# Encoder block on eight cores: sums of squares moved into the loops ahead of each norm, both rope tables built in one place

## Chip, cores and metric

The kernel runs on all 8 cores of one Trainium2 chip. Each core takes one half (1024 tokens) of one of four sequences and computes its part alone; two cores that share a sequence exchange nothing, so each also computes the keys and values of the other half. The metric is the device time in microseconds of the slowest core.

## The reference

One encoder block on x (4 x 2048 tokens, width 2048), each stage behind its own RMSNorm:

```python
h = x + 0.5 * swiglu1(rmsnorm(x))                 # d_ff 5632
h = h + mixer(rmsnorm(h))                         # one input projection -> pool | q | k | v;
                                                  # 12 rotary heads, 3 dilated windows; 4 pool groups; output projection
h = h + cross_attention(rmsnorm(h), rmsnorm(mem)) # 4 heads, 256 memory tokens
h = h + 0.5 * swiglu2(rmsnorm(h))
out = rmsnorm(h)

def rmsnorm(x, g):  return x * rsqrt(mean(x * x) + eps) * g
def rope(t, pos):   # t1*cos - t2*sin, t2*cos + t1*sin, with cos and sin of pos * inv_freq
```

## The kernel before

Activations lie transposed: 128 channels on the partitions, 16 channel chunks, 1024 tokens as two halves of 512 columns. `HB` is the residual in fp32, `XN` its normed copy in bf16.

**Order.** The program is one straight list. `Tr.op` records every instruction with the tiles that it reads and writes, and `flush` writes them engine by engine in program order, with semaphore waits for the recorded dependences. So each engine runs its own instructions strictly in the order in which the source lists them; an instruction that waits holds back all later ones of its engine. `T.barrier()` makes PE, ACT, DVE and SP wait for everything issued so far; POOL takes the same wait at its next instruction that is not a load of the shared weight slots `WFM` (five slots, prefetched across barriers).

**Stages.** FFN on the other half of the sequence (`ffn`), norm, keys and values of the other half (12 heads, written to DRAM), FFN on the core's own half, norm, own q, k, v with attention in the background, pool groups, output projection, norm, memory norm, memory keys and values, cross attention, second FFN, final norm and store.

**Norm** (`_rmsnorm`, from L239). Per half: for each of the 16 chunks ACT squares `HB` into one of two buffers (L249) and PE multiplies by a matrix of ones in fp32, accumulating the sum over all channels in one PSUM bank; ACT takes the square root (L252), DVE the reciprocal (L255, 512 columns), and 16 DVE instructions scale the chunks into `XN` (L257). `rmsnorm` ends with a barrier, so the first matmul behind it, and the FFN's first loads of the down weights `wd` on POOL with the `wfm` loads queued behind them, wait for both halves. In the trace one fp32 matmul counts as two MATMULs (two passes).

**FFN** (`ffn`). Eleven groups of four d_ff blocks: gate and up projections, then the down projection, 32 steps of four matmuls and one DVE addition into `HB` (L357), on two alternating PSUM banks.

**Projections** (`proj_fm`). One `WFM` load on POOL, then for each half 16 matmuls into one of two banks and an eviction function. Work put in `deferred` (the second stage of rope, a swap matmul in fp32 and three DVE instructions) and one or more items of `bg` (value transposes, attention closures) are issued behind the eviction.

**Rope tables** (`make_cs`, from L363). A load of the positions on SP, 25 DVE instructions, nearly all over 1024 columns, one ACT sine instruction (L396) for each. It is called once for the other half and once for the own half, each time with a barrier behind it. The load of the own half of x into `HB` is issued on SP directly ahead of the first call's load.

Of the kernel before, what the change touches and what calls it, by code (L numbers as in the profile page):

```python
# [6 lines left out]
F32 = mybir.dt.float32  # L7
# [6 lines left out]
NT = 1024  # L14
# [116 lines left out]
def build_nc():  # L131
# [57 lines left out]
    UPH = sb("UPH", [128, 4, 16], F32)  # L189
    es0 = ExitStack()  # L190
# [43 lines left out]
    def rmsnorm(src, ntok, gcol, dst, st_unused, tag, store=False):  # L234
        with ExitStack() as st:
            _rmsnorm(src, ntok, gcol, dst, st, tag, store)
            T.barrier()

    def _rmsnorm(src, ntok, gcol, dst, st, tag, store=False):  # L239
        SQ = [sb("sq%s%d" % (tag, i), [128, 512], F32, st) for i in range(2)]  # L240
        RS = sb("rs" + tag, [128, NT], F32, st)
        nh = (ntok + 511) // 512
        w = min(ntok, 512)
        for hf in range(nh):
            sl = slice(hf * 512, hf * 512 + w)
            bk = bank('M')
            for c in range(KC):
                q = SQ[c % 2]
                act(lambda q=q, c=c, sl=sl: nc.scalar.activation(out=q[:, 0:w], in_=src[:, c, sl], func=AF.Square),  # L249
                    [('h', tag, c, hf)], [('sq', tag, c % 2)])  # L250
                mm(PS[bk][:, 0:w], ONF[:], q[:, 0:w], c == 0, c == KC - 1, [('sq', tag, c % 2)], bk)
            act(lambda sl=sl, bk=bk: nc.scalar.activation(out=RS[:, sl], in_=PS[bk][:, 0:w], func=AF.Sqrt,  # L252
                                                          bias=EPSB[:], scale=1.0 / D),
                [('ps', bk)], [('rs', tag, hf)])
            dve(lambda sl=sl: nc.vector.reciprocal(out=RS[:, sl], in_=RS[:, sl]), [('rs', tag, hf)], [('rs', tag, hf)])  # L255
            for c in range(KC):
                dve(lambda c=c, sl=sl: nc.vector.scalar_tensor_tensor(  # L257
                    out=dst[:, c, sl], in0=src[:, c, sl], scalar=GN[:, gcol * KC + c:gcol * KC + c + 1],
                    in1=RS[:, sl], op0=ALU.mult, op1=ALU.mult),
                    [('h', tag, c, hf), ('rs', tag, hf)], [('xn', tag, hf)] + ([('h', tag, c, hf)] if dst is src else []))  # L260
# [6 lines left out]
    bg = []  # L267
    bg_rate = [1]

    def run_hooks():  # L270
        run = deferred[:]
        del deferred[:]
        for f in run:
            f()
        for _ in range(bg_rate[0]):
            if bg:
                bg.pop(0)()

    def drain_all():
        while deferred or bg:  # L280
            run = deferred[:]
            del deferred[:]
            for f in run:
                f()
            if bg:
                bg.pop(0)()

    def xnk(tag='main'):
        return lambda hf: [('xn', tag, hf)]

    def proj_fm(Wr, cb, nk, rhs_fn, widths, evac_fn, rhs_reads, cls='A'):
        slot = wfm_i[0] % NWFM
        wfm_i[0] += 1
        load('pool', WFM[slot][:, 0:nk, :], Wr[cb].rearrange("p (k c) -> p k c", c=128)[:, 0:nk, :], ('wfm', slot), [('wfm', slot)])
        for hf, w in enumerate(widths):
            bk = bank(cls)
            rr = rhs_reads(hf) if callable(rhs_reads) else rhs_reads
            for k in range(nk):
                mm(PS[bk][:, 0:w], WFM[slot][:, k, :], rhs_fn(k, hf), k == 0, k == nk - 1,
                   [('wfm', slot)] + rr, bk)  # L300
            prev = deferred[:]
            del deferred[:]
            evac_fn(hf, bk)
            new = deferred[:]
            del deferred[:]
            for f in prev:
                f()
            deferred.extend(new)
            for _ in range(bg_rate[0]):
                if bg:  # L310
                    bg.pop(0)()

    def ffn(Wgu, Wd, gcol, tag):
        with ExitStack() as st:
            rmsnorm(HB, NT, gcol, XN, st, 'main')
# [4 lines left out]
            for gi in range(NF // G):  # L320
# [40 lines left out]
            T.barrier()  # L361

    def make_cs(pos_ap, COS, SIN, st, tag):  # L363
        PI_ = sb("posi" + tag, [128, NT], I32, st)
        A = sb("ang" + tag, [128, NT], F32, st)
        Kf = sb("kf" + tag, [128, NT], F32, st)
        Ki = sb("ki" + tag, [128, NT], I32, st)
        R = sb("rr" + tag, [128, NT], F32, st)
        Mk = sb("mk" + tag, [128, NT], F32, st)
# [4 lines left out]
        for which, dst in ((0, SIN), (1, COS)):  # L374
# [21 lines left out]
            act(lambda dst=dst: nc.scalar.activation(out=dst[:], in_=R[:], func=AF.Sin), ['r'], [('cs', which)])  # L396
        dve(lambda: nc.vector.tensor_scalar(out=SIN[:], in0=SIN[:], scalar1=CST[:, 1:2], scalar2=None, op0=ALU.mult),
            [('cs', 0)], [('cs', 0)])

    def make_rope(COS, SIN, st, tag):  # L400
        QF = [sb("qf%s%d" % (tag, i), [128, 512], F32, st) for i in range(2)]
        T1 = [sb("t1%s%d" % (tag, i), [128, 512], F32, st) for i in range(2)]
        T2 = [sb("t2%s%d" % (tag, i), [128, 512], F32, st) for i in range(2)]
        ri = [0]

        def rope(bk, hf, dst, dst_key):
# [5 lines left out]
            def stage2():  # L412
# [3 lines left out]
                    [('qf', i), ('cs', 1)], [('t1', i)])  # L416
                dve(lambda: nc.vector.tensor_tensor(out=T2[i][:], in0=PS[b2][:], in1=SIN[:, sl], op=ALU.mult),  # L417
                    [('ps', b2), ('cs', 0)], [('t2', i)])
                dve(lambda: nc.vector.tensor_tensor(out=dst, in0=T1[i][:], in1=T2[i][:], op=ALU.add),
                    [('t1', i), ('t2', i)], [dst_key])  # L420
            deferred.append(stage2)
# [34 lines left out]
    ffn(w1gu, w1d, 0, 'f1o')  # L456
    with ExitStack() as st:
        rmsnorm(HB, NT, 1, XN, st, 'main')
# [3 lines left out]
        with ExitStack() as st2:  # L462
            make_cs(pos_oth, COS, SIN, st2, 'o')
            T.barrier()
# [6 lines left out]
        for hd in range(12):  # L471
            g = hd // 4
            i = hd % 2
            proj_fm(win1, 2 * hd, KC, xr, [512, 512],
                    lambda hf, bk, i=i: rope(bk, hf, KST[i][:, hf * 512:(hf + 1) * 512], ('kst', i, hf)),
                    xnk(), 'A')
# [5 lines left out]
            load('sp', scr_k[hd], KST[i][:], ('st', 'k', i), [('scrk', hd)], reads=[('kst', i, 0), ('kst', i, 1)])  # L482
# [7 lines left out]
            bg.append(vt_bg)  # L490
        for gpl in range(4):
# [10 lines left out]
    ffn(w1gu, w1d, 0, 'f1')  # L502
    with ExitStack() as st:
        rmsnorm(HB, NT, 1, XN, st, 'main')
        CCa = sb("cca", [128, 4, NT], BF16, st)
        with ExitStack() as sta:
            COS = sb("cos2", [128, NT], F32, sta)
            SIN = sb("sin2", [128, NT], F32, sta)
            with ExitStack() as st2:
                make_cs(pos_own, COS, SIN, st2, 'w')  # L510
                T.barrier()
            rope = make_rope(COS, SIN, sta, 'w')
# [129 lines left out]
        with ExitStack() as stp:  # L642
# [49 lines left out]
            for oc in range(KC):  # L692
                def ev_o(hf, bk, oc=oc):
                    sl = slice(hf * 512, (hf + 1) * 512)
                    dve(lambda: nc.vector.tensor_tensor(out=HB[:, oc, sl], in0=PS[bk][:], in1=HB[:, oc, sl], op=ALU.add),
                        [('ps', bk), ('h', 'main', oc, hf)], [('h', 'main', oc, hf)])
                proj_fm(wout, oc, 8, lambda k, hf: (CCp[:, k, hf * 512:(hf + 1) * 512] if k < 4
                                                    else CCa[:, k - 4, hf * 512:(hf + 1) * 512]),
                        [512, 512], ev_o, ['ccp', 'cca'], 'C')
# [4 lines left out]
    with ExitStack() as st:  # L704
        rmsnorm(HB, NT, 2, XN, st, 'main')
# [3 lines left out]
        with ExitStack() as st2:  # L709
# [3 lines left out]
            rmsnorm(MF, 256, 3, MN, st2, 'mem')  # L713
# [8 lines left out]
        for cb in range(KC):  # L722
            i = cb % 2

            def ev_cv(hf, bk, i=i, cb=cb):
# [10 lines left out]
                deferred.append(st2_)  # L736
# [46 lines left out]
        for hh in range(5):  # L783
# [10 lines left out]
            if hh >= 1:  # L794
                h0 = hh - 1
                for oc in range(KC):
                    def ev_co(hf, bk, oc=oc):
                        sl = slice(hf * 512, (hf + 1) * 512)
                        dve(lambda: nc.vector.tensor_tensor(out=HB[:, oc, sl], in0=PS[bk][:], in1=HB[:, oc, sl], op=ALU.add),  # L799
                            [('ps', bk), ('h', 'main', oc, hf)], [('h', 'main', oc, hf)])  # L800
                    proj_fm(wco, h0 * 16 + oc, 4, lambda k, hf, h0=h0: OCh[h0 % 2][:, k, hf * 512:(hf + 1) * 512],
# [136 lines left out]
```

How the kernel before makes its waits and increments, by code:

```python
    def flush(self):  # L100
        nc = self.nc
        for (idx, eng, fn, deps, dk) in self.ops:
            E = self.engs[eng]
            for t in deps:
                if t[0] == 'E':
                    sm = self.sem[t[1]]
                    v = self.milval[t[2]]
                else:
                    if t[1] not in self.dsem:
                        self.dsem[t[1]] = self.es.enter_context(nc.semaphore("d%d" % len(self.dsem)))
                    sm = self.dsem[t[1]]
                    v = t[2]
                if self.waited[eng].get(t[:2], 0) >= v:
                    continue
                E.wait_ge(sm, v)
                self.waited[eng][t[:2]] = v
            if fn is None:
                continue
            ins = fn()
            if dk is not None:
                if dk not in self.dsem:
                    self.dsem[dk] = self.es.enter_context(nc.semaphore("d%d" % len(self.dsem)))
                ins.then_inc(self.dsem[dk], 16)
            elif idx in self.mil:
                self.cnt[eng] += 1
                self.milval[idx] = self.cnt[eng]
                ins.then_inc(self.sem[eng], 1)
        self.ops = []
```

## Time and profile before

| | |
|---|---|
| runs shown | 4691.47 and 5016.97 us, median 4854.22 |
| the profiled execution | 4693.34 us |
| its span, slowest core (core 2) | 4691.8 us (cores: 4668.0 to 4691.8) |
| PE (matmul) busy | 4071.1 us, 87% |
| DVE, ACT, POOL busy | 34%, 11%, 7% |
| chain that ended last | PE 85%, DVE 6%, DMA 4%, issue 3%, ACT 1% |

The page gives the busy time of each engine, the span in slices, the DMA queues, the chain of work that ended last (followed back from the last instruction to what released it), the costliest groups by line, and the DMA issues. The timeline view lists instructions in order of time, with the idle time before each and what ended it. Because the helper `mm` records every matmul, all of them stand under L214 and all DMAs under L218; the names of the tiles tell them apart.

### The profile page before, as it was taken

Reading aid. Unit: us, or ns where it says so; the run is one execution under the profiler, and the core shown is the slowest. Engines: PE = TensorE matmul, PEld = TensorE weight load, DVE = VectorE, ACT = ScalarE, POOL = GpSimd, SP = SyncE. Lnnn points to the kernel's source line nnn. Section 1 sums busy time; section 2 is a strip of 40 time slices with the busy share of each in tenths; the row PEclk is TensorE's granted clock in tenths of the full one; section 3 lists DMA queues with packets and bytes.
Section 4 is the critical chain, followed back from the end, with each engine's and each line's share of the span. In section 5 each row is a group of like instructions: output and inputs, shape, how many; then the busy total and the mean of one; then the engine's idle time right before and its main releaser. Section 6 shows DMA issues by size and latency. Waiting matters only on the chain.

```text
span 4691.8 us, 49643 instructions; the slowest of 8 cores (4668.0 to 4691.8 us)
## 1 busy us (share of the span) xinstructions
PE 4071.1 (87%) x18130; PEld 1748.5 (37%) x18472; DVE 1596.9 (34%) x2276; ACT 532.9 (11%) x905; POOL 314.2 (7%) x597
## 2 busy tenths in 40 slices
PE   3999999993996999999995888566887799999996
PEld 1443444431442344344332444225332344344342
DVE  2233233234222332332335444340346222323324
ACT  2000000002121000000012222121102000000002
POOL 0000000000000000000000000001110000000000
PEclk8999999997998999999997999789999899999998
DMA  5543543532434335335321331228331544344331
GB/s 120 84 81 56 84 78 59 85 55 76 82 76 84 65 61 92 63 63 91 63 36 37 67 59 37 42 54 149 47 48 23 94 81 82 54 85 78 54 68 72
DMA packets 108154, 326.51 MB, mean 70 GB/s; under 512 B 11536, under 2 KB 22032, under 8 KB 107920
## 3 DMA queue, kind: packets, MB, share of 16 engines
q0 software_dynamic: 85776, 281.19, 35.5%
q1 hardware_dynamic: 22144, 42.13, 2.7%
q8 instruction: 156, 2.56, 0.2%
q14 instruction: 78, 0.64, 0.0%
HBM read 589.74 MB, written 14.68 MB: 129 GB/s over the span
## 4 chain that ended last, share of the span: by engine, by line
PE 85%; DVE 6%; DMA 4%; issue 3%; ACT 1%; DVEq 0%; SPq 0%; POOL 0%; ACTq 0%; POOLq 0%
PE ps L214 84%; DVE XN L257 2%; DMA wfm<-wcv 1%; DMA wfm<-w1gu 1%; DVE rd L772 1%; DMA posio<-pos_oth 1%; DVE rsmain L255 1%; DVE actb L343 0%; PE ps L443 0%; DMA HB<-xT_oth 0%; DMA wfm<-w2gu 0%; DMA wfm<-wck 0%; DVE HB L357 0%; DVE HB L257 0%; ACT pe L559 0%
## 5 line engine op out<-in xcount | busy, mean ns | idle before, releaser
L214 PE MATMUL ps<-XN,wfm 128*128 128x512 bf16 (+1 forms) x10901 | 2424.3, 381 | 269.3 <-ACT cos L396 121.0
L214 PEld LDWEIGHTS ps<-XN,wfm 128*128 128x128 bf16 x11136 | 1088.0, 99 | 1581.1 <-issue 331.3
L214 PE MATMUL ps<-actb,wd 128*128 128x512 bf16 x4137 | 995.2, 377 | 66.8 <-DVE actb L343 13.6
L357 DVE SCALAR_TENSOR_TENSOR HB<-ps,HB 128x512 f32<-128x512 f32 x1056 | 729.5, 692 | 325.7 <-PE ps L214 325.3
L343 DVE TENSOR_TENSOR actb<-sg,ps 128x512 bf16<-128x512 f32 x264 | 181.6, 688 | 1716.0 <-PE ps L214 1716.0
L214 PEld LDWEIGHTS ps<-actb,wd 128*128 128x128 bf16 x4224 | 341.1, 96 | 715.5 <-issue 452.7
L341 ACT ACTIVATE sg<-ps 128x512 f32<-128x512 f32 x264 | 157.6, 597 | 2593.3 <-PE ps L214 2593.2
L214 PE MATMUL ps<-sqmain,ONF 128*128 128x512 f32 x448 | 235.7, 656 | 64.4 <-ACT sqmain L249 62.6
L218 POOL DMA_DIRECT2D wfm<-w1gu x176 | 93.2, 532 | 1691.8 <-PE ps L214 1683.1
L249 ACT ACTIVATE sqmain<-HB 128x512 f32<-128x512 f32 x224 | 139.4, 628 | 321.0 <-DVE HB L357 119.6
L214 PEld LDWEIGHTS ps<-sqmain,ONF 128*128 128x128 f32 x448 | 74.7, 200 | 222.1 <-issue 221.6
L257 DVE SCALAR_TENSOR_TENSOR XN<-HB,GN,rsmain 128x512 bf16<-128x512 f32 x192 | 144.3, 751 | 20.5 <-DVE XN L257 0.5
L214 PE MATMUL ps<-och,wfm 128*128 128x512 bf16 x500 | 120.7, 380 | 8.9 <-DVE HB L799 5.6
L799 DVE TENSOR_TENSOR HB<-ps,HB 128x512 f32<-128x512 f32 x128 | 88.6, 692 | 84.3 <-PE ps L214 84.3
L255 DVE RECIPROCAL rsmain<-rsmain 128x512 f32<-128x512 f32 x14 | 46.9, 3353 | 170.7 <-ACT rsmain L252 170.7
L218 POOL DMA_DIRECT2D wfm<-w2gu x88 | 46.6, 532 | 844.8 <-PE ps L214 836.0
L214 PE MATMUL ps<-mn,wfm 128*128 128x256 bf16 x512 | 62.2, 278 | 42.5 <-DMA wfm<-wcv 16.8
L218 POOL DMA_DIRECT2D wfm<-win x68 | 36.0, 530 | 842.7 <-PE ps L214 827.4
L772 DVE RECIPROCAL rd<-ps 128x512 f32<-128x512 f32 x8 | 26.9, 3358 | 182.9 <-PE ps L214 182.8
L214 PEld LDWEIGHTS ps<-och,wfm 128*128 128x128 bf16 x512 | 43.5, 97 | 85.8 <-issue 52.7
L417 DVE TENSOR_TENSOR t2w<-ps,sin 128x512 f32<-128x512 f32 x48 | 33.2, 692 | 123.6 <-PE ps L214 123.6
L214 PEld LDWEIGHTS ps<-mn,wfm 128*128 128x128 bf16 x512 | 49.1, 99 | 54.1 <-issue 47.9
(134 smaller groups left out, 1217.2 us busy)
## 6 DMA issues: line engine op xcount, KB each, us to landing
wfm<-w1gu POOLq DMA_DIRECT2D x176, 512.0 KB, 6.6
wd<-w1d POOLq DMA_DIRECT2D x88, 512.0 KB, 13.2
wfm<-w2gu POOLq DMA_DIRECT2D x88, 512.0 KB, 5.3
wfm<-win POOLq DMA_DIRECT2D x68, 512.0 KB, 5.3
wd<-w2d POOLq DMA_DIRECT2D x44, 512.0 KB, 11.1
HB<-xT_oth SPq DMA_DIRECT2D x2, 4096.0 KB, 23.3
HB<-xT_own SPq DMA_DIRECT2D x2, 4096.0 KB, 22.7
wfm<-wck POOLq DMA_DIRECT2D x16, 512.0 KB, 9.9
```

What stands on the lines that cost most here:

```text
L214: T.op('pe', lambda: nc.tensor.matmul(out, lhsT, rhs, start=start, stop=stop), reads, [('ps', bk)])
L218: T.op(eng, lambda: E.dma_start(out=out, in_=in_), reads, writes, dk=key)
L249: act(lambda q=q, c=c, sl=sl: nc.scalar.activation(out=q[:, 0:w], in_=src[:, c, sl], func=AF.Square), [('h', tag, c, hf)], [('sq', tag, c ...
L255: dve(lambda sl=sl: nc.vector.reciprocal(out=RS[:, sl], in_=RS[:, sl]), [('rs', tag, hf)], [('rs', tag, hf)])
L257: dve(lambda c=c, sl=sl: nc.vector.scalar_tensor_tensor(out=dst[:, c, sl], in0=src[:, c, sl], scalar=GN[:, gcol * KC + c:gcol * KC + c + 1 ...
L341: act(lambda: nc.scalar.activation(out=q[:], in_=PS[gb][:], func=AF.Silu), [('ps', gb)], [('sg', qi)])
L343: dve(lambda: nc.vector.tensor_tensor(out=ACTB[s][:, hf * 512:(hf + 1) * 512], in0=q[:], in1=PS[bk][:], op=ALU.mult), [('sg', qi), ('ps', ...
L357: dve(lambda oc=oc, sl=sl, bk=bk: nc.vector.scalar_tensor_tensor(out=HB[:, oc, sl], in0=PS[bk][:], scalar=0.5, in1=HB[:, oc, sl], op0=ALU. ...
L417: dve(lambda: nc.vector.tensor_tensor(out=T2[i][:], in0=PS[b2][:], in1=SIN[:, sl], op=ALU.mult), [('ps', b2), ('cs', 0)], [('t2', i)])
L772: dve(lambda: nc.vector.reciprocal(out=RD[pi][:], in_=PS[bd][:]), [('ps', bd)], [('rd', pi)])
L799: dve(lambda: nc.vector.tensor_tensor(out=HB[:, oc, sl], in0=PS[bk][:], in1=HB[:, oc, sl], op=ALU.add), [('ps', bk), ('h', 'main', oc, hf) ...
```

## The change

The norm is split. `stat_acc` squares one chunk of one half and puts its ones-matmul in a list with a delay, counted in calls of `hook()`; `norm_apply` is the rest (square root, reciprocal, 16 scalings per half), with no barrier. The squares and sums of a norm are issued inside the loop that writes the residual ahead of it: the last down-projection group of each FFN, the output projection, the last head of cross attention. For the own x, which comes from DRAM, 32 background items (`bg_low`) do it during the other half's keys. Only the first norm and the memory norm still compute their sums in one piece (`norm_stats`). Three square buffers replace two. The other half's mixer stage calls `make_cs` for both halves at its start, with shared temporaries and no barrier; all twelve value projections now come ahead of the twelve key projections. `hook()` now runs ahead of the eviction function, where the deferred work ran behind it.

```diff
+    def stat_acc(src, c, hf, w, tag, banks, delay):
+        i = sqi[0] % 3
+        sqi[0] += 1
+        sl = slice(hf * 512, hf * 512 + w)
+        act(lambda: nc.scalar.activation(out=SQG[i][:, 0:w], in_=src[:, c, sl], func=AF.Square),
+            [('h', tag, c, hf)], [('sqg', i)])
+        bk = banks[hf]
+
+        def st2():
+            mm(PS[bk][:, 0:w], ONF[:], SQG[i][:, 0:w], c == 0, c == KC - 1, [('sqg', i)], bk)
+        if delay:
+            defer(st2, delay)
+        else:
+            st2()
...
+    def norm_apply(src, ntok, gcol, dst, tag, banks, store=False):
...
+            bk = banks[hf]
             act(lambda sl=sl, bk=bk: nc.scalar.activation(out=RS[:, sl], in_=PS[bk][:, 0:w], func=AF.Sqrt,
                                                           bias=EPSB[:], scale=1.0 / D),
...
+    def hook():
+        run = []
+        keep = []
+        for e in deferred:
+            e[0] -= 1
+            (run if e[0] <= 0 else keep).append(e)
+        deferred[:] = keep
+        for e in run:
+            e[1]()
         for _ in range(bg_rate[0]):
             if bg:
                 bg.pop(0)()
+        if bg_low:
+            bg_low.pop(0)()
...
-            prev = deferred[:]
-            del deferred[:]
+            hook()
             evac_fn(hf, bk)
...
-    def ffn(Wgu, Wd, gcol, tag):
+    def ffn(Wgu, Wd, gcol, banks_in, full_stats):
         with ExitStack() as st:
-            rmsnorm(HB, NT, gcol, XN, st, 'main')
+            if full_stats:
+                norm_stats(HB, NT, 'main', banks_in)
+            norm_apply(HB, NT, gcol, XN, 'main', banks_in)
...
+                        hook()
+                        if gi == NF // G - 1:
+                            stat_acc(HB, oc, hf, 512, 'main', (6, 7), 2)
+            drain_all()
             T.barrier()
...
-        T1 = [sb("t1%s%d" % (tag, i), [128, 512], F32, st) for i in range(2)]
-        T2 = [sb("t2%s%d" % (tag, i), [128, 512], F32, st) for i in range(2)]
+        T1 = [sb("t1%s" % tag, [128, 512], F32, st)] * 2
+        T2 = [sb("t2%s" % tag, [128, 512], F32, st)] * 2
...
-    ffn(w1gu, w1d, 0, 'f1o')
+    ffn(w1gu, w1d, 0, (6, 7), True)
     with ExitStack() as st:
-        rmsnorm(HB, NT, 1, XN, st, 'main')
+        norm_apply(HB, NT, 1, XN, 'main', (6, 7))
         load_x(xT_own, 'xw')
...
-        with ExitStack() as st2:
-            make_cs(pos_oth, COS, SIN, st2, 'o')
-            T.barrier()
+        temps = cs_temps(st)
+        make_cs(pos_oth, COS, SIN, temps, 'o')
+        make_cs(pos_own, COS2, SIN2, temps, 'w')
...
         for hd in range(12):
...
-            proj_fm(win1, 2 * hd, KC, xr, [512, 512],
-                    lambda hf, bk, i=i: rope(bk, hf, KST[i][:, hf * 512:(hf + 1) * 512], ('kst', i, hf)),
-                    xnk(), 'A')
...
             proj_fm(win1, 2 * hd + 1, KC, xr, [512, 512], ev_v, xnk(), 'B')
...
+            if hd == 5:
+                for hf in range(2):
+                    for c in range(KC):
+                        bg_low.append(lambda c=c, hf=hf: stat_acc(HB, c, hf, 512, 'main', (4, 5), 1))
+        for hd in range(12):
+            i = hd % 2
+            proj_fm(win1, 2 * hd, KC, xr, [512, 512],
+                    lambda hf, bk, i=i: rope(bk, hf, KST[i][:, hf * 512:(hf + 1) * 512], ('kst', i, hf)),
+                    xnk(), 'A')
+            defer(lambda hd=hd, i=i: load('sp', scr_k[hd], KST[i][:], ('st', 'k', i), [('scrk', hd)],
+                                          reads=[('kst', i, 0), ('kst', i, 1)]), 2)
...
-    ffn(w1gu, w1d, 0, 'f1')
+    ffn(w1gu, w1d, 0, (4, 5), False)
...
-        rmsnorm(HB, NT, 2, XN, st, 'main')
+        norm_apply(HB, NT, 2, XN, 'main', (6, 7))
...
-            rmsnorm(MF, 256, 3, MN, st2, 'mem')
+            norm_stats(MF, 256, 'mem', (6, 7))
+            norm_apply(MF, 256, 3, MN, 'mem', (6, 7))
             T.barrier()
...
-    ffn(w2gu, w2d, 4, 'f2')
-    with ExitStack() as st:
-        rmsnorm(HB, NT, 5, HB, st, 'main', store=True)
-        T.barrier(final=True)
+    ffn(w2gu, w2d, 4, (6, 7), False)
+    norm_apply(HB, NT, 5, HB, 'main', (6, 7), store=True)
+    T.barrier(final=True)
```

## Rows read from the trace of the kernel before

**Rows 1.** Lines view, whole kernel: busy us, mean ns | idle, releasers

```profile
L214 PE MATMUL ps<-XN,wfm 128*128 128x512 bf16 (+1 forms) x10901 | 2424.3, 381 | 269.3 <-ACT cos L396 121.0 <-DMA wfm<-w1gu 81.2 <-DMA wfm<-w2gu 36.8
```

**Rows 2.** Timeline, first FFN to first projection: start us, duration, engine, line

```profile
1038.70 22.90 PE L214 MATMUL ps<-actb,wd 128*128 128x512 bf16 x91 [0.41 <-DVE actb L343]
...
1069.93 0.69 DVE L357 SCALAR_TENSOR_TENSOR HB<-ps,HB 128x512 f32<-128x512 f32 x1 [0.17 <-PE ps L214]
...
1072.26 15.89 PE L214 MATMUL ps<-sqmain,ONF 128*128 128x512 f32 x32 [2.44 <-ACT sqmain L249]
...
1090.32 3.35 DVE L255 RECIPROCAL rsmain<-rsmain 128x512 f32<-128x512 f32 x1 [19.70 <-ACT rsmain L252]
...
1112.85 13.58 DVE L257 SCALAR_TENSOR_TENSOR XN<-HB,GN,rsmain 128x512 bf16<-128x512 f32 x16
...
1157.04 0.69 DVE L371 CAST ango<-posio 128x1024 f32<-128x1024 int32 x1 [30.61 <-DMA posio<-pos_oth]
...
1180.37 1.06 ACT L396 ACTIVATE cos<-rro 128x1024 f32<-128x1024 f32 x1 [8.61 <-DVE rro L394]
...
1182.37 9.36 PE L214 MATMUL ps<-XN,wfm 128*128 128x512 bf16 x31 [74.14 <-ACT cos L396]
```

**Rows 3.** Timeline, PE in the key projections

```profile
1255.47 1.02 PE L214 MATMUL ps<-qfo,SWP 128*128 128x512 f32 x2
1256.33 3.62 PE L214 MATMUL ps<-XN,wfm 128*128 128x512 bf16 x16
1259.79 1.02 PE L214 MATMUL ps<-qfo,SWP 128*128 128x512 f32 x2
```

**Rows 4.** Timeline, start of the kernel

```profile
12.24 3.20 SPq L218 DMA_DIRECT2D HB<-xT_oth  x2
...
71.70 13.59 DVE L257 SCALAR_TENSOR_TENSOR XN<-HB,GN,rsmain 128x512 bf16<-128x512 f32 x16
...
108.27 17.02 PE L214 MATMUL ps<-XN,wfm 128*128 128x512 bf16 x68 [40.91 <-DMA wfm<-w1gu]
```

**Rows 5.** DMA queues from 10 to 120 us: packets, MB, share of 16 engines

```profile
q0 software_dynamic: 1323, 4.83, 28.8%
q1 hardware_dynamic: 4177, 8.41, 23.9%
```

**Rows 6.** Timeline, start of the second FFN

```profile
1393.91 3.75 PE L214 MATMUL ps<-XN,wfm 128*128 128x8 bf16 x112
...
1457.25 2.12 POOL L218 DMA_DIRECT2D wd<-w1d  x4 [75.23 <-issue]
...
1477.49 22.83 PE L214 MATMUL ps<-XN,wfm 128*128 128x512 bf16 x96 [40.33 <-DMA wfm<-w1gu]
```

**Rows 7.** Timeline, end of the second FFN to the query projections

```profile
2439.62 0.69 DVE L357 SCALAR_TENSOR_TENSOR HB<-ps,HB 128x512 f32<-128x512 f32 x1 [0.41 <-PE ps L214]
...
2525.03 8.75 PE L214 MATMUL ps<-XN,wfm 128*128 128x512 bf16 x31 [46.83 <-ACT cos L396]
```

**Rows 8.** Timeline, output projection to the memory keys

```profile
3083.95 0.69 DVE L695 TENSOR_TENSOR HB<-ps,HB 128x512 f32<-128x512 f32 x1 [1.03 <-PE ps L214]
...
3161.68 1.75 DVE L255 RECIPROCAL rsmem<-rsmem 128x256 f32<-128x256 f32 x1 [21.84 <-ACT rsmem L252]
...
3173.39 12.58 PE L214 MATMUL ps<-mn,wfm 128*128 128x256 bf16 x96 [12.38 <-DVE mn L257]
```

**Rows 9.** Timeline, start of the last FFN

```profile
3584.09 0.69 DVE L799 TENSOR_TENSOR HB<-ps,HB 128x512 f32<-128x512 f32 x1 [0.17 <-PE ps L214]
...
3660.18 10.14 PE L214 MATMUL ps<-XN,wfm 128*128 128x512 bf16 x34 [36.77 <-DMA wfm<-w2gu]
```

**Rows 10.** Lines view: statistic matmuls of the main norms

```profile
L214 PE MATMUL ps<-sqmain,ONF 128*128 128x512 f32 x448 | 235.7, 656 | 64.4 <-ACT sqmain L249 62.6
```

**Rows 11.** Timeline, attention: a DMA issue during a long VectorE instruction

```profile
2654.59 6.55 DVE L610 RECIPROCAL den<-den 128x1024 f32<-128x1024 f32 x1
...
2657.13 0.53 POOL L218 DMA_DIRECT2D wfm<-win  x1 [8.56 <-PE ps L214]
```

More of the change, by code:

```diff
@@ L189, in build_nc @@
     UPH = sb("UPH", [128, 4, 16], F32)
+    SQG = [sb("sqg%d" % i, [128, 512], F32) for i in range(3)]
+    RS = sb("RS", [128, NT], F32)
+    COS2 = sb("COS2", [128, NT], F32)
+    SIN2 = sb("SIN2", [128, NT], F32)
     es0 = ExitStack()
@@ L232, in build_nc, with norm_stats @@
     es0.close()
-    def rmsnorm(src, ntok, gcol, dst, st_unused, tag, store=False):
-        with ExitStack() as st:
-            _rmsnorm(src, ntok, gcol, dst, st, tag, store)
-            T.barrier()
-    def _rmsnorm(src, ntok, gcol, dst, st, tag, store=False):
-        SQ = [sb("sq%s%d" % (tag, i), [128, 512], F32, st) for i in range(2)]
-        RS = sb("rs" + tag, [128, NT], F32, st)
+    sqi = [0]
+    def stat_acc(src, c, hf, w, tag, banks, delay):
[11 more added lines that the diff above has]
+            st2()
+    def norm_stats(src, ntok, tag, banks):
+        nh = (ntok + 511) // 512
+        w = min(ntok, 512)
+        for hf in range(nh):
+            for c in range(KC):
+                stat_acc(src, c, hf, w, tag, banks, 0)
+    def norm_apply(src, ntok, gcol, dst, tag, banks, store=False):
         nh = (ntok + 511) // 512
@@ L245, in _rmsnorm @@
             sl = slice(hf * 512, hf * 512 + w)
[L246 to L251, printed above, removed]
+            bk = banks[hf]
             act(lambda sl=sl, bk=bk: nc.scalar.activation(out=RS[:, sl], in_=PS[bk][:, 0:w], func=AF.Sqrt,
                                                           bias=EPSB[:], scale=1.0 / D),
-                [('ps', bk)], [('rs', tag, hf)])
-            dve(lambda sl=sl: nc.vector.reciprocal(out=RS[:, sl], in_=RS[:, sl]), [('rs', tag, hf)], [('rs', tag, hf)])
+                [('ps', bk)], [('rs', hf)])
+            dve(lambda sl=sl: nc.vector.reciprocal(out=RS[:, sl], in_=RS[:, sl]), [('rs', hf)], [('rs', hf)])
             for c in range(KC):
@@ L267, in build_nc, with defer @@
     bg = []
+    bg_low = []
     bg_rate = [1]
-    def run_hooks():
-        run = deferred[:]
-        del deferred[:]
-        for f in run:
-            f()
+    def defer(fn, delay=1):
+        deferred.append([delay, fn])
+    def hook():
[7 more added lines that the diff above has]
+            e[1]()
         for _ in range(bg_rate[0]):
@@ L277, in run_hooks @@
                 bg.pop(0)()
+        if bg_low:
+            bg_low.pop(0)()
     def drain_all():
-        while deferred or bg:
+        while deferred or bg or bg_low:
             run = deferred[:]
             del deferred[:]
-            for f in run:
-                f()
+            for e in run:
+                e[1]()
             if bg:
                 bg.pop(0)()
+            elif bg_low:
+                bg_low.pop(0)()
     def xnk(tag='main'):
@@ L500, in build_nc @@
         T.barrier()
-    ffn(w1gu, w1d, 0, 'f1')
+    ffn(w1gu, w1d, 0, (4, 5), False)
     with ExitStack() as st:
-        rmsnorm(HB, NT, 1, XN, st, 'main')
+        norm_apply(HB, NT, 1, XN, 'main', (6, 7))
         CCa = sb("cca", [128, 4, NT], BF16, st)
         with ExitStack() as sta:
[L507 to L512, printed above, removed]
+            rope = make_rope(COS2, SIN2, sta, 'w')
             QG = sb("qg", [128, 3, NT], BF16, sta)
```

44 lines of the change are left out of this document (17 added, 27 removed).

## The prediction

> **What bounds it now.** I read the lines view first: the projection matmuls wait 269 us, of that 121 on the last rope table and 118 on weight loads for an FFN [rows 1]. The timeline of the places where the projections start then shows why PE stands there: a norm between two barriers, its sums, scalings, then tables or weight loads one after the other [rows 2, 4, 6 to 9]. Elsewhere PE works almost without gaps. So only those seven places are worth costing; a matmul that is moved out of one into a loop in which PE is the bound is still paid.
>
> The sum is made on the profiled execution (4693.3 us, span 4691.8). The two runs shown lie at 4691 and 5017 and their median, 4854, between them; my number is for executions like the profiled one.
>
> **Prices.** A 512-column fp32 matmul amid bf16 work: 1256.33 - 1255.47 = 0.86 us; sixteen bf16 matmuls: 1259.79 - 1256.33 = 3.46, so 0.216 each [rows 3]. A down-projection step takes (1069.93 - 1038.70) / 32 = 0.98 us, of which 4 x 0.216 = 0.865 is matmul: a gap of 0.11 that a statistic matmul can fill [rows 2]. Reciprocal and 16 scalings of one half: 3.35 + 0.1 + 13.58 = 17.05. From the end of the sums to the reciprocal, table load and square root: 1090.32 - (1072.26 + 15.89) = 2.2 [rows 2].
>
> **The fused norm.** Let E be the start of the last addition into the residual. Before, both halves of XN are ready at 1112.85 + 13.58 = 1126.4, which is E + 56.5 [rows 2]. After, 29 of the 32 statistic matmuls run inside the loop: 29 x 0.86 - 32 x 0.11 = 21.4 us more. The rest (last addition 0.7, square, remaining matmuls) is at most 0.7 + (1072.26 - 1070.62) + 0.86 = 3.2; I take 3.0. Then a barrier (0.5, out of that same 1.64), 2.2, and twice 17.05, since DVE scales the halves one after the other and the first half no longer hides behind the second half's sums: E + 61.2. **The fusion alone makes XN 4.7 us later.** What it gives back: without a barrier behind the norm, PE does the first half's 16 matmuls ahead of the second half (3.5 us), and weight loads run beside the scalings.
>
> **Place by place** (gain positive):
> - Second FFN. Before: PE ends at 1393.91 + 3.75 = 1397.7 and starts again at 1477.5 [rows 6]. After: 32 x 0.86 = 27.5 inside the key projections, where PE has no gap to fill; then 0.5 + 2.2 + 34.1 - 3.5. It restarts at 1458.5: **+19.0**. The weights come 1477.49 - 1457.25 = 20.2 after the first `wd` issue [rows 6]; that now starts at the barrier, as the scalings do, and is covered by their 36.8; without that cover the gain is gone.
> - Query projections. 2439.6 + 61.2 - 3.5 = 2497.3 against 2525.0 [rows 7]: **+27.7**, nearly all of it the table that is no longer built here.
> - Memory keys. The output projection has 8 matmuls a step and no gap: E + 64.7 = 3148.6. The memory load and sums hide behind the main norm's scalings; from the memory reciprocal to the first matmul 3173.39 - 3161.68 = 11.7 remains. 3160.4 against 3173.4 [rows 8]: **+13.0**.
> - Last FFN. 3584.1 + 61.2 - 3.5 = 3641.8 against 3660.2 [rows 9]: **+18.4**.
> - Final norm: the later XN and nothing back: **-4.7**.
> - First norm. Both halves' squares now precede the first square root on ACT, so the first half's scalings take the slot of the second's (71.70 to 85.3) and the second ends at 102.3; less 3.5 against 108.27 that is +9.4 [rows 4]; at most +13 with a third square buffer. But `wd` and `wfm` loads now start with the load of x at 12.24. In 110 us, x holds the 16 DMA engines for 23.9% = 26 us and these loads for 28.8% = 32 us [rows 5]. Shared evenly, x ends at about 12.24 + 2 x 26 + 3 = 67; the second sums then end at 67 + 16 = 83 against some 67.5 now (71.70 less reciprocal and root): 9.4 - 15.5 = -6, and I take **-8** because PE starts slowly after idling (31 matmuls in 9.36 us at 1182.37, 6.7 at full pace [rows 2]); ends +13 (x served first) and -12 (weights served first: 32 us in place of 26).
>
> **The step that decides: the tables stay on the path.** `make_cs` is listed ahead of the value projections, and its four ACT sine instructions with it. ACT runs in order, and the value evictions are ACT copies behind them. The value projections have two banks: PE does one head (32 matmuls), then waits for a bank until ACT has passed the last cosine. Time of that: the first half of x is free for loading after the first scalings, the second half at E + 61.2 = 1131.1, and the positions are queued behind it on SP. Before, positions arrived 30.6 us after both halves of x were issued [rows 2]; with half of x issued 17 us sooner I take 17 (ends 13 and 31): 1148. One table pair takes 1180.37 + 1.06 - 1157.04 = 24.4 [rows 2]; two, 48.8: 1197. PE goes on at 1197.6 with 6.9 us of work done; 1190.7 against 1182.4: **-8.3**. The second table's cost has moved, not gone; queued behind the waiting ACT are the value copies, behind them PE.
>
> The eviction behind the hook: priced at nothing, because the other bank's 16 matmuls (3.46 us) cover it; without cover I allow 5 us either way for the attention stage. Single T1 and T2 buffers: DVE runs their users in order anyway. Values ahead of keys: same instructions, nothing.
>
> **Sum:** 19.0 + 27.7 + 13.0 + 18.4 - 4.7 - 8 - 8.3 = 57. **4693 - 57 = 4636 us**, 1.2% less.
>
> Its own range: the ends of the first norm and the positions are together -25 and +18. The in-line price of a statistic matmul: not under 0.86; in its own loop it took 15.89 / 16 = 0.99 [rows 2], and 192 x 0.13 = 25 more. They will hardly all meet, so 4610 to 4672.
>
> By the Trainium skill, DMA: Bandwidth & Descriptors, section Queues, rings and completion order, each DMA engine takes turns between queues by packet, not by time. No run here yet shows two full queues; with the larger packets of the weight loads that would put the first norm at its end of -12, and the sum at 4640.
>
> **Rivals.**
> - *The tables hide.* If ACT did not hold the value copies, PE would go on at 1131.1 less 3.5, 54.8 ahead of 1182.4 instead of 8.3 behind: 4573. For it: DVE and ACT have little else to do there. Against it: the order in the list. 0.11.
> - *The weight loads don't start beside the scalings.* If DVE kept POOL from issuing, second and last FFN would start 20.2 after the scalings and without the 3.5: 2 x 23.7 lost, 4683. Against it: an issue of 0.53 us amid a DVE reciprocal of 6.55 [rows 11]. 0.07. The Trainium skill, SBUF — State Buffer, section Who interferes with whom, says that VectorE instructions in two-port modes lock GpSimd out, which would hold up descriptors; the row agrees for a reciprocal, and none shows it for the scalings.
> - *Slower: the statistic matmuls cost more in line.* Place: the six loops, 192 matmuls, each behind an addition, a square and two semaphores. The break-even is 57 / 192 = 0.30 more, 1.16 each. At the mean of the norm's own records, 2 x 0.656 = 1.31 [rows 10], 86 us go: 4722. At twice 0.86, if PE fell to the 1.2 GHz level by waiting, 165: 4801. Against it: the delay of two steps (1.7 us each) covers the 0.7 + 1.6 of addition and square. 0.06, a third of it past 2%.
>
> **Chances.** Forecast 0.72; rivals 0.11, 0.07, 0.06; 0.04 for what I don't see. About 2% (94 us) is what a measurement of this kernel tells from no change: faster than that is the first rival, a tail of the forecast and of the unseen, 0.17; slower 0.03; within, 0.80. The range 4600 to 4690 takes in the forecast's own and the POOL rival, and leaves out the first and the last.
>
> **What would show it.** In the trace after: PE idle some 60 us in the other half's mixer after exactly 32 matmuls, released by ACT behind the second cosine; PE starting on one half of XN and pausing some 10 us at each norm; steps of 1.72 us in the last down-projection group; first weights landed ahead of the first scaled half; x landing at 60 to 70 us. A restart near 1131 in that mixer would make the prediction wrong by the first rival; steps over 2 us, by the last.

## The result, and the profile after

The changed kernel takes 4644.3 us, the median of runs from 4643.4 to 4645.5, against 4689.8 to 4692.2 for the kernel before; the ratio of the two is 0.990, with a 95% interval from 0.9885 to 0.9915. The profiled execution took 4644.5 us (span 4642.9), 48.9 us less of span than the one before. In some executions, whatever the kernel, the cores of a die show a lower granted clock and the time is some per cent longer (4842 to 5230 us here, and the 5017 of the table above); all times in this document are of the others.

In the lines view of the changed kernel the projection matmuls still wait 238.6 us, against 269.3 before [rows 1]. The columns are as there: busy, mean, idle, releasers.

```profile
L218 PE MATMUL ps<-XN,wfm 128*128 128x512 bf16 (+1 forms) x11136 | 2457.8, 382 | 238.6 <-DVE XN L273 108.5 <-ACT vts L500 64.7 <-DMA wfm<-w1gu 22.9
```

The waits have new names: the table's cosine and most of the weight loads are replaced by the scalings of XN (`XN` on DVE) and by the value copies on ACT (`vts`). The timeline of the changed kernel (start, duration, engine, line, idle time and releaser) shows the seven places in order:

```profile
58.04 1.28 ACT L244 ACT_TABLE_LOAD   x1 [58.04 <-DMA HB<-xT_oth]
...
60.11 30.72 PE L218 MATMUL ps<-sqg,ONF 128*128 128x512 f32 x64 [60.11 <-ACT sqg L244]
...
106.84 5.43 PE L218 MATMUL ps<-XN,wfm 128*128 128x512 bf16 x16 [16.01 <-DVE XN L273]
...
123.78 11.54 PE L218 MATMUL ps<-XN,wfm 128*128 128x512 bf16 x44 [11.51 <-DVE XN L273]
...
1071.33 0.69 DVE L378 SCALAR_TENSOR_TENSOR HB<-ps,HB 128x512 f32<-128x512 f32 x1 [1.03 <-PE ps L218]
...
1073.05 0.69 DVE L378 SCALAR_TENSOR_TENSOR HB<-ps,HB 128x512 f32<-128x512 f32 x1 [1.03 <-PE ps L218]
...
1125.21 6.53 PE L218 MATMUL ps<-XN,wfm 128*128 128x512 bf16 x16 [20.19 <-DVE XN L273]
...
1142.05 4.95 PE L218 MATMUL ps<-XN,wfm 128*128 128x512 bf16 x16 [10.31 <-DVE XN L273]
...
1163.25 0.69 DVE L395 CAST ang<-posi 128x1024 f32<-128x1024 int32 x1 [21.34 <-DMA posi<-pos_oth]
...
1209.91 1.06 ACT L420 ACTIVATE COS<-rr 128x1024 f32<-128x1024 f32 x1 [9.46 <-DVE rr L418]
1210.87 1.05 ACT L500 CAST vts<-ps 128x512 bf16<-128x512 f32 x2
1211.69 5.96 PE L218 MATMUL ps<-XN,wfm 128*128 128x512 bf16 x16 [64.69 <-ACT vts L500]
...
1448.35 2.04 PE L218 MATMUL ps<-XN,wfm 128*128 128x8 bf16 x64 [1.60 <-DVE UPH L524]
...
1454.23 2.12 POOL L222 DMA_DIRECT2D wd<-w1d  x4 [18.37 <-issue]
1454.70 3.35 DVE L271 RECIPROCAL RS<-RS 128x512 f32<-128x512 f32 x1 [2.82 <-ACT RS L268]
1456.31 2.68 POOL L222 DMA_DIRECT2D wfm<-w1gu  x5
1458.17 13.59 DVE L273 SCALAR_TENSOR_TENSOR XN<-HB,GN,RS 128x512 bf16<-128x512 f32 x16
...
1474.47 5.98 PE L218 MATMUL ps<-XN,wfm 128*128 128x512 bf16 x16 [22.93 <-DMA wfm<-w1gu]
...
1488.85 41.46 PE L218 MATMUL ps<-XN,wfm 128*128 128x512 bf16 x182 [8.39 <-DVE XN L273]
...
2490.61 6.49 PE L218 MATMUL ps<-XN,wfm 128*128 128x512 bf16 x16 [20.73 <-DVE XN L273]
...
2507.55 6.56 PE L218 MATMUL ps<-XN,wfm 128*128 128x512 bf16 x16 [10.45 <-DVE XN L273]
...
3129.64 1.75 DVE L271 RECIPROCAL RS<-RS 128x256 f32<-128x256 f32 x1
...
3141.28 3.93 PE L218 MATMUL ps<-mn,wfm 128*128 128x256 bf16 x18 [27.93 <-DVE mn L273]
...
3595.89 5.12 PE L218 MATMUL ps<-XN,wfm 128*128 128x512 bf16 x16 [20.55 <-DMA wfm<-w2gu]
...
3611.90 2.72 PE L218 MATMUL ps<-XN,wfm 128*128 128x512 bf16 x6 [10.89 <-DVE XN L273]
```

Each place can now be priced against the same place before. I take the restart on the second half of XN, less the work that PE had already done on the first half (3.5 us), and compare with the restart before [rows 2, 4, 6 to 9]. In the other half's mixer it is the restart behind the tables, less 6.9 us; the memory keys have no half to start on. The kernel is then 12.0 us late behind the first norm (123.78 - 3.5 - 108.27), 22.4 late in the other half's mixer, 7.9 late in the second FFN, 21.0 early at the query projections, 32.1 early at the memory keys, 51.8 early in the last FFN and 48.9 early at the end. The differences of neighbours are the gains of the places, each with the stage that leads up to it:

| place | forecast | measured | core by core |
|---|---|---|---|
| first norm | -8 | -12.0 | -13.3 |
| other half's mixer | -8.3 | -11.2 (the first FFN between gave 0.8) | -11.9 (with the FFN) |
| second FFN, with the key stage | +19.0 | +14.5 | +11.5 |
| query projections | +27.7 | +28.9 | +28.3 |
| memory keys | +13.0 | +11.1 | +13.3 |
| last FFN | +18.4 | +19.7 | +17.3 |
| final norm | -4.7 | -2.9 | -3.2 |
| sum | 57 | 48.9 | 42.0 |

The third column compares the slowest core of either execution, core 2 before and core 7 after. The last one, worked out in the same way, compares each of the eight cores with itself and gives the mean. The cores of one execution lie up to 23.8 us apart before and 12.6 after, so a difference of 2 or 3 us at one place of the third column can be one of the cores shown.

### The profile page after: what moved, and what is told of

Read it like the earlier page. It is cut to its first block, busy times and chain, and to the rows that moved or that the text cites. A ratio compares the mean times of both kernels' runs of the same rounds, so it can differ in the third digit from the quotient of the medians.

```text
span 4642.9 us, 50038 instructions; the slowest of 8 cores (4630.3 to 4642.9 us)
## 1 busy us (share of the span) xinstructions
PE 4059.3 (87%) x18472; PEld 1768.8 (38%) x18472; DVE 1596.6 (34%) x2276; ACT 524.1 (11%) x904; POOL 314.3 (7%) x597
## 4 chain that ended last, share of the span: by engine, by line
PE 84%; DVE 8%; DMA 3%; issue 3%; ACT 1%; DVEq 0%; ACTq 0%; SPq 0%; POOL 0%; POOLq 0%
PE ps L218 83%; DVE XN L273 3%; DMA wfm<-wcv 1%; DVE RS L271 1%; DMA HB<-xT_oth 1%; DVE rd L800 1%; DVE den L636 1%; DVE HB L273 1%; DVE actb L364 0%; DMA wfm<-wck 0%; DMA posi<-pos_oth 0%; PE ps L467 0%; ACT pe L585 0%; DVEq L115 0%; DMA wfm<-win 0%
## 5 line engine op out<-in xcount | busy, mean ns | idle before, releaser
L218 PE MATMUL ps<-XN,wfm 128*128 128x512 bf16 (+1 forms) x11136 | 2457.8, 382 | 238.6 <-DVE XN L273 108.5
L218 PE MATMUL ps<-actb,wd 128*128 128x512 bf16 x4224 | 1011.2, 377 | 49.4 <-DVE actb L364 14.9
L218 PE MATMUL ps<-sqg,ONF 128*128 128x512 f32 (+1 forms) x480 | 235.3, 590 | 71.8 <-ACT sqg L244 71.6
L244 ACT ACTIVATE sqg<-HB 128x512 f32<-128x512 f32 x224 | 141.0, 630 | 244.7 <-PE ps L218 184.9
L273 DVE SCALAR_TENSOR_TENSOR XN<-HB,GN,RS 128x512 bf16<-128x512 f32 x192 | 144.2, 751 | 20.8 <-DVE XN L273 0.9
L218 PEld LDWEIGHTS ps<-sqg,ONF 128*128 128x128 f32 x480 | 92.2, 195 | 124.0 <-issue 97.1
L271 DVE RECIPROCAL RS<-RS 128x512 f32<-128x512 f32 (+1 forms) x15 | 48.6, 3242 | 105.2 <-ACT RS L268 105.2
L441 DVE TENSOR_TENSOR t2w<-ps,SIN 128x512 f32<-128x512 f32 x48 | 33.2, 691 | 122.3 <-PE ps L218 122.3
```

The source lines that it names most:

```text
L218: T.op('pe', lambda: nc.tensor.matmul(out, lhsT, rhs, start=start, stop=stop), reads, [('ps', bk)])
L244: act(lambda: nc.scalar.activation(out=SQG[i][:, 0:w], in_=src[:, c, sl], func=AF.Square), [('h', tag, c, hf)], [('sqg', i)])
L273: dve(lambda c=c, sl=sl: nc.vector.scalar_tensor_tensor(out=dst[:, c, sl], in0=src[:, c, sl], scalar=GN[:, gcol * KC + c:gcol * KC + c + 1 ...
```

## Experiments

Times are compared with the changed kernel's 4644.3 us. The edits are shown shortened. The first three ask which of its stalls can be had back.

**The sines listed later.**

```
-        make_cs(pos_oth, COS, SIN, temps, 'o')
-        make_cs(pos_own, COS2, SIN2, temps, 'w')
+        sines = make_cs(temps[0], COS, SIN, ...) + make_cs(POS2, COS2, SIN2, ...)
...
             bg.append(vt_bg)
+            if hd in (7, 9, 10, 11):
+                sines[(7, 9, 10, 11).index(hd)]()   # ACT: Sin, in place
```

> The four sine instructions are listed after value heads 7, 9, 10 and 11 instead of ahead of head 0; the position loads keep their place behind the load of x, the vector-engine work of both tables keeps its place too (each table's angle is reduced in the table's own buffer). Theory (the activation engine, in order, keeps the value copies behind the sines, and the matmuls behind the copies): the idle stretch of 64.7 us after 32 matmuls goes, the table chain runs under the value loop; 4645 - 60 = 4585, within 4578 to 4592. Rival (the positions or the vector engine's table chain hold the stage whatever the order on the activation engine, since the keys need the tables): a gain of at most 15 us, 4630 to 4645.

Measured: 4585.7 us, 58.6 less, as the theory says. (For the later sines, each table is also reduced in its own buffer, and the two position loads have a tile each.) The timeline of this kernel, other half's mixer:

```profile
1124.47 6.35 PE L218 MATMUL ps<-XN,wfm 128*128 128x512 bf16 x16 [20.19 <-DVE XN L273]
1141.31 9.91 PE L218 MATMUL ps<-XN,wfm 128*128 128x512 bf16 x32 [10.49 <-DVE XN L273]
...
1174.81 5.09 PE L218 MATMUL ps<-XN,wfm 128*128 128x512 bf16 x16 [4.97 <-ACT vts L510]
```

PE goes on past 32 matmuls. What is left of the 64.7 us is 4.97, when ACT waits for a value store that is queued on SP behind the load of x. The vector engine's table work is the same and starts 5.6 us later than in the changed kernel, so its length was never the cost: the place of four ACT instructions in the listing was.

**Positions ahead of x.** The position loads go to the front of the queue, into two tiles; the sines stay where the change put them.

```
+        load('sp', temps[0][:], pos_oth, ('k', 'poso'), [('posi', 'o')])
+        load('sp', temps_w[0][:], pos_own, ('k', 'posw'), [('posi', 'w')])
         load_x(xT_own, 'xw')
```

> Both position loads are issued ahead of the load of the own half of x, into two buffers; the sines stay ahead of the value loop. Theory (positions queued behind x delay the table chain by the 21.3 us between the last scaling and their landing): the chain starts right behind the last scaling, and the projections go on 21 us sooner: 4645 - 21 = 4624, between 4619 and 4629. Rival (the order of the sines alone sets it, positions are no part of it): no change, 4640 to 4650.

Measured: 4625.4, 18.9 less. The timeline of this kernel:

```profile
1105.62 0.34 SPq L222 DMA_DIRECT2D posi<-pos_oth  x1
...
1141.60 0.69 DVE L394 CAST ang<-posi 128x1024 f32<-128x1024 int32 x1
...
1189.93 6.54 PE L218 MATMUL ps<-XN,wfm 128*128 128x512 bf16 x16 [43.09 <-ACT vts L502]
```

The table starts right behind the last scaling, and PE still waits 43 us for it. The positions are 21.6 of the 64.7 and the sines' place is all of it; the two gains are not to be added.

**Weights behind x.**

```
                     load('pool', WD[s][:], ..., ('wd', s), [('wd', s)],
+                         reads=[('h', 'main', KC - 1, 1)] if full_stats and f == 0 else [])
```

> The first weight load of the first FFN, and so all loads queued behind it, waits until both halves of x have landed. Theory (the first norm is late because weight loads share the DMA engines with x): the second half of x lands at some 40 us instead of 59, the first projection starts some 20 us sooner: 4645 - 20 = 4625, between 4618 and 4630; the weights, issued at 40, are there before the first scaled half. Rival (the first norm is bound by the squares and sums, or now waits for the weights that come later): no gain, 4640 to 4655.

Measured: 4618.6, 25.8 less. First the DMA view of the changed kernel from 10 to 120 us (packets, MB, share of 16 engines; the last line has KB of one transfer and the median time to landing), then the timeline of the experiment:

```profile
q0 software_dynamic: 1296, 4.72, 25.4%
q1 hardware_dynamic: 4128, 8.39, 24.6%
...
HB<-xT_oth SPq DMA_DIRECT2D x2, 4096.0 KB, 52.2
```

```profile
29.89 1.28 ACT L244 ACT_TABLE_LOAD   x1 [29.89 <-DMA HB<-xT_oth]
...
43.43 2.26 POOL L222 DMA_DIRECT2D wd<-w1d  x4 [42.73 <-issue]
...
77.92 6.00 PE L218 MATMUL ps<-XN,wfm 128*128 128x512 bf16 x15 [16.55 <-DVE XN L273]
...
94.45 1.01 PE L218 MATMUL ps<-XN,wfm 128*128 128x512 bf16 x2 [10.52 <-DVE XN L273]
```

The bytes of both queues are nearly as before [rows 5]; what has moved is when they run. The first half of x lands at 29.9 instead of 58.0, and PE restarts at 94.45 instead of 123.78, 29.3 us sooner. Of these the first FFN takes back 2.1 (its last addition starts at 1075.10 against 1102.32), and 25.8 remain in the time. The weights, 31 us later, are still there in time: the wait named is the scalings.

**The first norm half by half.** `norm_apply` takes the sums of a half right ahead of that half's root, at the first norm only.

```
+            if stats:
+                for c in range(KC):
+                    stat_acc(src, c, hf, w, tag, banks, 0)
             act(... AF.Sqrt ...)
```

> Only the first norm's order: squares and sums of the first half, its root and scalings, and then the second half's, in place of both halves' squares ahead of the first root. Theory (the listing puts the first half's scalings behind the second half's squares, 13 us at the most as was worked out before, and DVE then does 34 us in a row): 4645 - 14 = 4631, between 4627 and 4636. Rival (the landing of x at 58 sets the norm, both halves within 2 us of each other): no change, 4641 to 4648.

Measured: 4631.5, 12.8 less. The order of the halves and the landing of x are two prices of the first norm; the last experiment has both edits.

**The fusion undone.** The next experiment takes every sum of squares out of the loops and uses the half-by-half form at the norm, without a barrier; tables and first norm stay as changed.

```
-                        if gi == NF // G - 1:
-                            stat_acc(HB, oc, hf, 512, 'main', (6, 7), 2)
...
-    ffn(w1gu, w1d, 0, (4, 5), False)
+    ffn(w1gu, w1d, 0, (6, 7), False)          # norm_apply(..., stats=True)
```

> The sums of squares are taken out of the down-projection, key, output and memory-output loops and made half by half at the norm (sums, root, scalings of the first half, then of the second) with three square buffers and without a barrier behind the norm; the first norm and the tables stay as changed. Theory (a sum in the loop is paid on TensorE at 0.86 us a matmul, while in the norm the second half's sums hide behind the first half's scalings, so the fusion alone loses): 8.8 us less at each of the query, memory, last FFN and final norms and 16 less at the second FFN: 4645 - 51 = 4594, between 4585 and 4605. Rival (the fusion itself gains, by filling gaps of the loops): slower than the changed kernel, 4655 to 4700, the more so as 160 matmuls come back to the path between the stages.

Measured: 4592.8, 51.5 less than the changed kernel, against 51 expected; the forecast had left the other half's mixer out of the sum. The trace below is of a further execution of this kernel:

> The kernel with the sums half by half at the norms once more, for its trace: 4593 as timed before. By place, against the changed kernel: key stage to second FFN 16 less, query, memory and last FFN 8.8 less each, final norm 8.8 less; the other half's mixer 0 to 9 less, since the positions wait for the last scaling there.

Measured: 4591.6. The timeline of that run at the second FFN:

```profile
1433.61 3.35 DVE L274 RECIPROCAL RS<-RS 128x512 f32<-128x512 f32 x1 [19.23 <-ACT RS L271]
1434.17 13.97 PE L218 MATMUL ps<-sqg,ONF 128*128 128x512 f32 x32 [2.73 <-ACT sqg L244]
...
1450.82 3.61 PE L218 MATMUL ps<-XN,wfm 128*128 128x512 bf16 x16 [2.67 <-DVE XN L276]
...
1467.77 54.81 PE L218 MATMUL ps<-XN,wfm 128*128 128x512 bf16 x240 [13.34 <-DVE XN L276]
```

The second half's sums (13.97 us) lie beside the first half's reciprocal and scalings, so they cost PE nothing. Against the changed kernel the restarts on the second half are 6.4 us earlier in the mixer (1135.62 against 1142.05, though this run began the first FFN 1.4 later), then 21.1, 29.7, 42.0 and 44.3 earlier, and 52.9 at the end. So the places give some 6 to 8, 15, 9, 12, 2 and 9. Core by core the means are 8.5, 14.4, 7.9, 11.8, 3.7 and 7.8. Two places miss the 8.8 in either count, so that the sum agrees with the forecast is in part luck. Memory is some 3 better: the output projection has no gaps that a sum could fill, and 32 x 0.11 = 3.5 is what the gaps of a down projection are worth. The last FFN is 6.5 worse on the core shown. Some 3 of these are the sums of its own norm, which took 15.67 and 17.02 us at a granted clock of 0.89 and 0.82, where those of the second FFN's second half took 13.97 at 1.00; another 3 are lost between the memory keys and the last addition, where 18.4 us are saved (431.3 to 412.9) and not 21.4. **Against a norm that only loses its barriers, the fusion itself is a loss of some 52 us**; all that the change gained came from what was taken out along with it.

**The barrier put back** ahead of the weight loads of the second and the last FFN:

```
             norm_apply(HB, NT, gcol, XN, 'main', banks_in)
+            if not full_stats:
+                T.barrier()
```

> A barrier put back between the norm and the weight loads of the second and of the last FFN; all else as changed. Theory (what the fusion gave there came from the missing barrier: weight loads beside the scalings and a first half of XN used early): both places restart some 20 us behind the second half's scalings and without the 3.5 us of early matmuls, 23.7 each: 4645 + 47 = 4692, between 4685 and 4700, that is all of the change's gain. Rival (the weights were there anyway, or the gain is the shorter norm): 4645 to 4655.

Measured: 4697.7, 53.3 more, and 1.0011 of the kernel before (0.9995 to 1.0027). Its timeline:

```profile
1477.29 13.58 DVE L273 SCALAR_TENSOR_TENSOR XN<-HB,GN,RS 128x512 bf16<-128x512 f32 x16
1493.22 2.12 POOL L222 DMA_DIRECT2D wd<-w1d  x4 [55.24 <-issue]
...
1514.15 6.21 PE L218 MATMUL ps<-XN,wfm 128*128 128x512 bf16 x17 [60.45 <-DMA wfm<-w1gu]
```

From the first issue to the first matmul it is 20.9 us here, 20.2 in the changed kernel (1474.47 - 1454.23) and 20.2 before [rows 6]. The load takes the same time beside the scalings as alone; the two missing barriers are worth the whole gain.

**The second table back** in the own half's mixer, ahead of a barrier:

```
-        make_cs(pos_own, COS2, SIN2, temps, 'w')
...
+            with ExitStack() as st2:
+                make_cs(pos_own, COS2, SIN2, cs_temps(st2), 'w')
+                T.barrier()
```

> The second table is made where it was before, behind the query norm and ahead of a barrier; the first stays as changed. Theory (hoisting moved its price without hiding it): the other half's mixer goes on 24.4 us sooner, the query projections start 26 to 29 later; 4645 + 3, between 4642 and 4653. Rival (the 28.8 us gained at the query projections is a gain of the hoist as a whole): 4665 to 4675.

Measured: 4649.7, 5.4 more, so the hoist moved the second table's price and saved little. That the 5.4 are its barrier is likely, but no run isolates it.

**Two small edits.** Evictions ahead of the hook's work again:

```
-            hook()
-            evac_fn(hf, bk)
+            hook(lambda: evac_fn(hf, bk))   # due entries set aside, eviction, then they run
```

> The eviction of a bank is listed ahead of the deferred work and the background closures again, as before the change; nothing else. Theory (the other bank's 16 matmuls cover the order): no change, 4640 to 4650. Rival (a later eviction holds banks in the attention and output stages, or an earlier one delays the rope): more than 5 us either way.

Measured: 4646.2, 1.9 more: next to nothing, as priced. And the loop over the four halo projections moved ahead of the key loop:

```
+        for gpl in range(4):                  # halo, listed first
...
         for hd in range(12):                  # keys
```

> The four halo projections are listed ahead of the key loop. Theory (the changed kernel's halo waits on DVE behind the last keys' rope, and its cold banks add about 2.3 us of the 4 that the key stage took beyond 27.5): 4645 - 2, between 4641 and 4645. Rival (the rest of the 4 us is elsewhere): no change.

Measured: 4651.4, 7 more: the theory missed. The two halo waits (0.7 and 1.6 us) went, but the last rope and the last key store then end the stage, and the second FFN restarted on its second half 4.9 us later (1493.74 against 1488.85). 2.2 of these were there at the first norm already, far ahead of the edit; what makes up the rest of the 7 I can't say.

**All together**: unfused, the first norm by halves, weights behind x, positions ahead of x, sines behind value heads 5, 7, 9 and 11.

> All of it together: sums unfused and half by half at every norm, the first one too; weights of the first FFN behind x; positions ahead of the load of the own half of x; sines listed after value heads 5, 7, 9 and 11. If the four causes are in different places and add: unfused 4593, less 60 for the sines, 26 for x, 14 for the first norm's halves: 4493, between 4480 and 4510. Rival (they overlap, or a gain is given back to the next wait, as weights that come later): 4530 or more. It should beat both kernels either way.

Measured: 4487.2 us, 0.957 of the kernel before (0.9542 to 0.9598). The lines view of this kernel:

```profile
L218 PE MATMUL ps<-XN,wfm 128*128 128x512 bf16 (+1 forms) x11136 | 2442.5, 380 | 97.7 <-DVE XN L276 75.7 <-DMA wfm<-win 17.1 <-ACT vts L510 3.0
```

The causes lie in different places, and their gains add at the least: 58.6 + 25.8 + 51.5 = 135.9 is what three of the edits gave singly and 148.7 with the 12.8 of the first norm's halves; 157.1 was measured. The 18.9 of the positions are left out, since they are part of the wait that the later sines remove. Where the 8.4 beyond the sum come from, I did not trace; they are not at the first norm, where PE restarts at 84.06, 39.7 us sooner than in the changed kernel, against 29.3 + 12.8 singly.

## Why the prediction came out as it did

The mechanism held and the sum was 8 us too large: 4636 forecast, 4644 measured, inside the forecast's own range of 4610 to 4672. What failed are sizes. Three terms of the sum were taken too favourably: the first norm by 4.0 us, the other half's mixer, through the positions, by 2.9, and the second FFN, through the key stage, by 4.5. The memory keys are 1.9 short, and the remaining places gave back 5.1.

One step failed outright: "about 2% (94 us) is what a measurement of this kernel tells from no change", on which its chances of faster, within and slower rest. In the result above the runs of either kernel lie within 2.4 us of each other, and the interval of the ratio leaves out 1, so a gain of 1.0% is told from none.

The terms:

- **The first norm**, -8 forecast, -12.0 measured. The step "shared evenly, x ends at about 67" had the end nearly right (12.2 + 58.1 = 70.3), but then took only the second half's sums behind it. The first half landed at 58.0, and PE did both halves' sums from 60.1 to 90.8, where I had 83. The -12.0 is the end that I gave for weights served first, but in part by luck: that end has x in at 73 (12.24 + 32 + 26 + 3) and only the second half's sums behind it, whereas x was in at 70.3 (the halves took 46.2 and 58.1 us to land) and both halves' sums ran behind the first. That is also where the rule on turn-taking by packet had put it (the Trainium skill, DMA: Bandwidth & Descriptors, section Queues, rings and completion order): 4640 by that sentence, nearer than mine. The time agrees with it; no run isolates the rule.
- **The positions**, 17 us taken, 21.3 measured: they were queued behind the second half of x, which was itself issued at the last scaling. Putting them first gave 18.9 back, so the step named the right wait.
- **The key stage**: PE took 31.4 us more from the mixer's restart to the end of the halo (1211.69 - 6.9 to 1451.5, against 1182.37 to 1397.7), not 27.5; the place gave +14.5 for +19.0, the largest miss. Core by core it is +11.5, since on other cores of the kernel before the weights of this FFN came sooner behind their issue, 15.9 us on core 1 against the 20.2 of core 2. 2.3 of the 4 are the halo's two waits on DVE; moving the halo did not give them back, and 1.6 have no place. The rest of that term was right: from there the restart came 20.2 us behind the first weight issue, under the scalings.
- **The memory keys**, 1.9 short between the two cores shown, but not core by core. From the start of the output projection to the memory keys the time is 147.1 us before and 133.7 after, a gain of 13.4 for 13.0, and the step from the memory reciprocal to the first matmul held (3141.28 - 3129.64 = 11.6 against 11.7). What is missing lies ahead, at the pool groups, whose weights keep PE waiting 17.3 us before and 20.0 after. That isn't the change: in the same execution of the changed kernel this wait is 16.7 us on core 0 and 21.9 on core 2.

Right by their own steps: 32 matmuls and then a stop of 64.7 us until ACT had passed the second cosine (some 60 forecast); steps of 1.72 us in the last down-projection group (1073.05 - 1071.33); pauses of 8 to 12 us between the halves; the eviction order at next to nothing. One sign did not come: the first weights were to land ahead of the first scaled half, and on the core shown came 2.7 us behind it in the second FFN (1474.47 against 1458.17 + 13.59) and 1.1 in the last. That cost nothing, since they were there ahead of the second half, for which PE has to wait anyway.

The rivals: *the tables hide* would have needed the sines elsewhere in the listing; with that one edit it came true, at 4586 where 4573 was worked out. *The weight loads don't start beside the scalings* is refuted: five issues of `wfm` took 2.68 us from 1456.31 on, 0.54 each, across the reciprocal's end and the first scaling, and the weights were there ahead of the second scaled half. The rule that had spoken for this rival (the Trainium skill, SBUF — State Buffer, section Who interferes with whom) is about VectorE's two-port modes; these issues were not held, and no run here shows whether a scaling or a reciprocal is in such a mode. So the row of which the prediction says that it agrees with the rule [rows 11], an issue of 0.53 us beside a reciprocal, speaks neither for it nor against it. *Dearer statistic matmuls* is refuted by the 1.72 us step, 0.86 each; in the key loop, the dearest, the 32 came to 31.4 us with all waits, 0.98 each, short of the break-even of 1.16.

What I had seen and not carried far enough is the fusion's price. The prediction put it at 4.7 us a norm against the norm with barriers. Against a norm that only loses its barriers it is 52 us in all, because a sum in a loop without gaps is paid in full while the sum in a norm lies under scalings that have to be waited for anyway.

## What to carry to other kernels

Before fusing a statistic into a loop, ask which engine is idle where it runs now: work under another engine's unavoidable chain is free, and in a loop bound by the same engine it is paid to the last instruction. When a table or a load is hoisted, follow each of its instructions down its own in-order queue and ask who stands behind it. A change of many parts should be timed part by part: here two missing barriers were worth all of the gain, and three other parts cost 136 us that could be had back.

## What the runs showed of the hardware

I had not expected the sums to keep TensorE's clock up. The windows view (length, then busy time of PE, PEld, DVE, ACT and POOL with instructions, granted clock, DMA share, GB/s) of the first 16 matmuls on the first half of XN in the second FFN and of the stretch ahead of them, in the changed kernel and then in the one with sums at the norm:

```profile
1451.00:1474.00 23.00, 0.55 (x21) 0.46 (x18) 18.06 (x20) 2.55 (x3) 4.76 (x9) 0.50 0.78 120
1474.40:1480.50 6.10, 5.98 (x16) 2.10 (x16) 5.37 (x8) 0.00 (x0) 0.00 (x0) 0.60 1.04 171
```

```profile
1434.00:1448.20 14.20, 13.97 (x32) 6.00 (x32) 12.73 (x14) 9.25 (x16) 0.00 (x0) 1.00 0.94 169
1450.80:1454.50 3.70, 3.61 (x16) 1.48 (x16) 3.60 (x2) 0.00 (x0) 0.00 (x0) 1.00 0.00 0
```

After 22.9 us of idling, at whose granted clock of 0.50 TensorE is at the lower of its two levels (1.2 GHz), they ran at 0.60 and took 5.98 us; after sums that ended 2.7 us earlier and ran at 1.00, at the full 2.4 GHz and 3.61. It costs little here, since the pause for the second half follows in both.

The second thing is how far two kinds of loads delay each other: the first 4 MB of x, with the other 4 queued behind them, took 46.2 us to land with 4.7 MB of weights in flight (58.04 less the issue at 11.8), and 17.3 without [rows 4, and 29.58 less 12.24 in that trace].
